# Issuing the first chunk's products of a projection among the preparations of its rows, and its table joins there too

**Profile.** One profiled execution on the slowest core, in us unless ns is written; L12 is line 12 of the kernel. 1 busy time (PEld: TensorE's weight loads), 2 busy tenths in 40 slices (PEclk: granted clock), 3 DMA queues, 4 the chain that ended last, 5 costly groups with the idle time before them and its releaser, 6 DMA issues.

```text
span 5008.7 us, 56025 instructions
## 1 busy us (share of the span) xinstructions
PE 4246.8 (85%) x18768; PEld 2562.1 (51%) x18768; DVE 2514.7 (50%) x5454; ACT 1775.8 (35%) x4676; POOL 1492.7 (30%) x1435
## 2 busy tenths in 40 slices
PE   6999999995437797678989889888898898888997
PEld 5888888884425565334434434344344343443361
DVE  3111111115632473336666666666666666666645
ACT  3111101114412364314444444444444444444433
POOL 0000000003530360103444444444344444344433
PEclk9999999996658899889999999999999999999989
DMA  8798998872157773648999999999999999999979
GB/s 265 257 320 303 304 320 278 301 244 87 72 166 269 254 227 116 222 158 371 420 421 418 413 421 405 419 418 412 421 414 412 421 406 420 419 406 418 412 297 386
DMA packets 317502, 1641.94 MB, mean 328 GB/s; under 512 B 43944, under 2 KB 85768, under 8 KB 175336
## 3 DMA queue, kind: packets, MB, share of 16 engines
q0 software_dynamic: 164720, 1168.36, 56.9%
q1 hardware_dynamic: 116576, 248.64, 14.6%
q10 hardware_dynamic: 35984, 222.30, 13.4%
HBM read 1550.39 MB, written 318.03 MB: 373 GB/s over the span
## 4 chain that ended last, share of the span: by engine, by line
DMA 29%; PE 19%; ACT 4%; issue 3%; POOL 1%; DVE 0%; DVEq 0%; POOLq 0%; SPq 0%; ACTq 0%; PEldq 0%
DMA ex_rows<-scratch_uv,ex_E 29%; PE ex_ps_y L2529 14%; PE ex_ps_q L2498 3%; PE ex_ps_t L2461 2%; ACT ex_diag L2254 1%; ACT ex_w L2246 1%; POOL ex_rows L2191 1%; ACT L2242 1%; ACT L2237 1%; ACT ex_gel L2242 0%; ACT L2213 0%; ACT L2211 0%; PE ex_ps_s L2511 0%; PE ex_ps_y L2523 0%; DVE ex_dots L2395 0%
## 5 line engine op out<-in xcount | busy, mean ns | idle before, releaser
L2529 PE MATMUL ex_ps_y<-ex_rows,ex_diag 128*128 128x512 f32 (+1 forms) x4224 | 2019.0, 613 | 313.4 <-ACT ex_diag L2254 290.8
L2395 DVE CUSTOM_DVE_ANT_0 ex_rows<-ex_rows,ex_n2u 128x1024 f32<-128x1024 f32 x1056 | 1294.2, 1226 | 938.9 <-DMA ex_rows<-scratch_uv,ex_E 922.4
L2191 POOL DMA_INDIRECT ex_rows<-scratch_uv,ex_E x1056 | 1142.4, 1082 | 1679.7 <-PE ex_ps_y L2529 1531.9
L2529 PEld LDWEIGHTS ex_ps_y<-ex_rows,ex_diag 128*128 128x128 f32 (+1 forms) x4224 | 748.4, 190 | 1476.2 <-ACT ex_diag L2254 736.8
L344 PE MATMUL pj_ps<-pj_w_hi,pj_nT 128*128 128x470 f32 x3072 | 700.2, 379 | 25.3 <-DVE pj_w_lo L233 12.6
L2242 ACT ACTIVATE ex_gel<-ex_dots 128x1 f32<-128x1 f32 x1056 | 214.0, 203 | 1354.8 <-DVE ex_dots L2395 1353.8
L344 PEld LDWEIGHTS pj_ps<-pj_w_hi,pj_nT 128*128 128x128 f32 x3072 | 580.6, 190 | 110.9 <-issue 31.1
L248 DVE COPY pj_zo<-pj_ps 128x470 f32<-128x470 f32 x96 | 61.4, 646 | 726.4 <-PE pj_ps L344 524.7
L2254 ACT ACTIVATE ex_diag<-ex_ident,ex_w 128x128 f32<-128x128 f32 x1024 | 411.1, 401 | 33.7
L344 PE MATMUL pj_ps<-pj_w_lo,pj_nT 128*128 128x470 f32 x1536 | 363.0, 378 | 0.0
L248 ACT COPY pj_zo<-pj_ps 128x470 f32<-128x470 f32 x96 | 51.9, 552 | 832.5 <-PE pj_ps L344 457.5
(11 more groups left out here) (368 smaller groups left out, 3677.1 us busy)
## 6 DMA issues: line engine op xcount, KB each, us to landing
pj_w<-in_w_in POOLq DMA_DIRECT2D x24, 1880.0 KB, 18.0
scratch_z<-pj_zo SPq DMA_DIRECT2D x192, 235.0 KB, 11.2
scratch_uv<-in_peer_u ACTq DMA_DIRECT2D x8, 4096.0 KB, 25.7
scratch_uv<-in_peer_v ACTq DMA_DIRECT2D x8, 4096.0 KB, 43.8
scratch_uv<-in_peer_u ACTq DMA_DIRECT2D x4, 8192.0 KB, 42.3
scratch_uv<-in_peer_v ACTq DMA_DIRECT2D x4, 8192.0 KB, 73.1
out_dk_s<-in_cache_dil_k ACTq DMA_DIRECT2D x8, 4088.0 KB, 44.0
out_dv_s<-in_cache_dil_v ACTq DMA_DIRECT2D x8, 4088.0 KB, 56.0
```

Source lines behind the costliest of these rows:

```text
L2191: pool.indirect_dma_start(out=rows[:, p % SLOTS, :], out_offset=None, in_=d["uv"], in_offset=bass.IndirectOffsetOnAxis(ap=E[:, turn % 4, k ...
L2395: nc.vector.tensor_tensor_reduce(out=row, in0=row, in1=n2u[:, tile % 2], scale=1.0, scalar=0.0, op0=ALU.mult, op1=ALU.add, accum_out=dots[ ...
L2529: last = nc.tensor.matmul(y[0:n, 512 * c:512 * c + 512], diag[:, p % DIAGS, 0:n], rows[:, p % SLOTS, D + 512 * c:D + 512 * c + 512], start ...
```

**Old kernel.**

| what | us |
|---|---|
| time, median of 3 runs (5003.94 to 5015.44) | 5007.52 |
| the profiled execution: its own time | 5010.36 |
| its span in the trace | 5008.7 |
| TensorE busy in the span | 4246.8 (85%) |
| VectorE busy | 2514.7 (50%) |
| ScalarE busy | 1775.8 (35%) |
| in the stretch 0 to 40 us: TensorE busy | 13.13 |
| in the stretch 40 to 80 us: TensorE busy | 26.38 |
| in the stretch 840 to 980 us: TensorE busy | 137.78 |

**Task.**

```python
n = rms_norm(x, ln1_g)
q_g, k_g, v_g, r_g, a_g, dil_qkv, q_m, gates = split_cols(n @ w_in)
kv = rms_norm(mem, mem_norm_g) @ w_mem_kv                 # memory rows
...
keep = min(window, wb + T)
return o, lse.transpose(0, 2, 1), kk[:, -keep:], vv[:, -keep:]   # caches shifted by T = 4
...
hpre = jnp.einsum('td,thkd->thk', xb, u_tab[eidx])        # peer_u
return jnp.einsum('thk,thkd->td', act, v_tab[eidx])       # peer_v
```

**Modification.** The nine steps of the first chunk are issued among the preparations: behind the turning of tile t TensorE runs the step of tile t - 1, for t from 1 to 9. The split of chunk 0 stands at tile 0, that of chunk 1 at tile 7, and the copies of the first products follow from tile 3 on. The first turn of the loop is written out for this on the three engines, and the loops begin at turn 1. The first table joins are issued at tile 5. The cache moves of a turn stand in its middle: behind the copies of the first chunk's steps (in turn 0 behind step 13) and no longer behind the joins. The squares, whose values nobody reads, go to a part of `nmT` that is written last, since `zo` now takes products early.

```diff
--- before.py
+++ after.py
@@ -108,7 +108,7 @@
         w = sb("w", [P, 2, KD, CW])
         nS = sb("nS", [P, KD, NS])
         zo = sb("zo", [P, BANKS, CW])
-        sq = zo[:].rearrange("p b c -> p (b c)")[:, 0:D]
+        sq = nmT[:, 1, :, P:2 * P]
         ps = ctx.enter_context(nc.psum_tensor("pj_ps", [P, 8, 512], fp32))
         consts_in, eps_set = sem("consts_in"), sem("eps_set")
         x_in = [sem(f"x_in{i}") for i in range(2)]
@@ -232,10 +232,10 @@
             dve.wait_ge(w_hi_done, chunk + 1)
             nc.vector.tensor_tensor(w_lo[:, slot], w[:, slot], w_hi[:, slot], ALU.subtract).then_inc(w_lo_done, 1)
 
-        def copies(eng, parity, i, copy, split):
-
-            for s in range(STEPS):
-                if s % XT == 4:
+        def copies(eng, parity, i, copy, split, steps=range(STEPS)):
+
+            for s in steps:
+                if split and s % XT == 4:
                     c = s // XT
                     split(eng, i * 2 + c + 1, (c + 1) % 2, i + (c + 1) // 2)
                 if s % 2 == parity:
@@ -259,13 +259,20 @@
 
         @block.scalar
         def _(act):
+            def join_tables(first, n):
+
+                for t, name in enumerate(("peer_u", "peer_v")):
+                    act.dma_start(d["uv"][bass.ds(first, n), t * D:(t + 1) * D], d[name][bass.ds(first, n), :]).then_inc(table_moved, 16)
+
             nc.scalar.preload_act_table_set(TABLES)
             act.wait_ge(eps_set, 1)
+            for b in range(0, BANKS, 2):
+                act.sem_inc(bank_out[b], 1)
             for t, (row, n, mem) in enumerate(tiles):
                 act.wait_ge(x_in[t % 2], 16 * (t // 2 + 1))
                 if t:
                     act.wait_ge(square_done, t)
-                nc.scalar.activation(sq[0:n, :], xin[0:n, t % 2, :], ACT.Square,
+                nc.scalar.activation(sq[0:n], xin[0:n, t % 2, :].rearrange("p (k e) -> p k e", k=KD), ACT.Square,
                                      accum_out=stat[0:n, 0, t:t + 1]).then_inc(square_done, 1)
                 act.wait_ge(square_done, t + 1)
                 nc.scalar.activation(stat[0:n, 1, t:t + 1], stat[0:n, 0, t:t + 1], ACT.Ln,
@@ -275,24 +282,32 @@
                                      scale=-0.5).then_inc(rms_done, 1)
                 if t:
                     take_hi(act, t - 1)
+                if t == 0:
+                    split_hi(act, 0, 0, 0)
+                if t == 7:
+                    split_hi(act, 1, 1, 0)
+                if t >= 3:
+                    copies(act, 0, 0, nc.scalar.copy, None, range(t - 3, t - 2))
+                if t == 5:
+                    join_tables(0, UV)
             take_hi(act, len(tiles) - 1)
-            split_hi(act, 0, 0, 0)
-            for b in range(0, BANKS, 2):
-                act.sem_inc(bank_out[b], 1)
-
-            def join_tables(first, n):
-
-                for t, name in enumerate(("peer_u", "peer_v")):
-                    act.dma_start(d["uv"][bass.ds(first, n), t * D:(t + 1) * D], d[name][bass.ds(first, n), :]).then_inc(table_moved, 16)
-
-            with act.Fori(0, DEC_B) as i:
-                join_tables(i * UV, UV)
+
+            def move_caches(i):
                 for name, wd, _ in CACHES:
                     old = d[f"cache_{name[:-1].replace('d', 'dil_')}{name[-1]}"][bass.ds(i, 1)]
                     kept = old[:, DEC_T:wd, :].rearrange("b w n -> (b w n)").rearrange("(s x) -> s x", s=P)
                     new = d[f"{name}_s"][bass.ds(i, 1)][:, 0:wd - DEC_T, :].rearrange("b w n -> (b w n)").rearrange("(s x) -> s x", s=P)
                     act.dma_start(new, kept).then_inc(cache_moved, 16)
-                copies(act, 0, i, nc.scalar.copy, split_hi)
+
+            copies(act, 0, 0, nc.scalar.copy, None, range(XT - 1, XT))
+            copies(act, 0, 0, nc.scalar.copy, split_hi, range(XT, XT + 5))
+            move_caches(0)
+            copies(act, 0, 0, nc.scalar.copy, None, range(XT + 5, STEPS))
+            with act.Fori(1, DEC_B) as i:
+                join_tables(i * UV, UV)
+                copies(act, 0, i, nc.scalar.copy, split_hi, range(XT))
+                move_caches(i)
+                copies(act, 0, i, nc.scalar.copy, split_hi, range(XT, STEPS))
             with act.Fori(DEC_B, CHUNKS // 2) as i:
                 join_tables(i * (2 * UV) - DEC_B * UV, 2 * UV)
                 copies(act, 0, i, nc.scalar.copy, split_hi)
@@ -304,6 +319,8 @@
         def _(dve):
             nc.vector.memset(eps[:], EPS).then_inc(eps_set, 1)
             dve.sem_inc(w_lo_done, 1)
+            for b in range(1, BANKS, 2):
+                dve.sem_inc(bank_out[b], 1)
             dve.wait_ge(consts_in, 48)
             for t, (row, n, mem) in enumerate(tiles):
                 dve.wait_ge(rms_done, t + 1)
@@ -315,17 +332,49 @@
                                                op0=ALU.mult, op1=ALU.mult).then_inc(xn_done, 1)
                 if t:
                     take_lo(dve, t - 1)
+                if t == 0:
+                    split_lo(dve, 0, 0, 0)
+                if t == 7:
+                    split_lo(dve, 1, 1, 0)
+                if t >= 3:
+                    copies(dve, 1, 0, nc.vector.tensor_copy, None, range(t - 3, t - 2))
             take_lo(dve, len(tiles) - 1)
-            split_lo(dve, 0, 0, 0)
-            for b in range(1, BANKS, 2):
-                dve.sem_inc(bank_out[b], 1)
-            with dve.Fori(0, CHUNKS // 2) as i:
+            copies(dve, 1, 0, nc.vector.tensor_copy, None, range(XT - 1, XT))
+            copies(dve, 1, 0, nc.vector.tensor_copy, split_lo, range(XT, STEPS))
+            with dve.Fori(1, CHUNKS // 2) as i:
                 copies(dve, 1, i, nc.vector.tensor_copy, split_lo)
             memory_copies(dve, 1, nc.vector.tensor_copy, split_lo)
 
         @block.tensor
         def _(pe):
             pe.wait_ge(consts_in, 48)
+            def product(out, rows, weights):
+                for m, (a, b) in enumerate(PARTS):
+                    for k in range(KD):
+                        last = nc.tensor.matmul(out, rows(a, k), weights(b, k), start=(m == 0 and k == 0), stop=(m == 2 and k == KD - 1))
+                last.then_inc(product_done, 1)
+
+            def quarters(bank, c):
+                for k in range(KD):
+                    for q, at in enumerate(Q_AT):
+                        last = nc.tensor.matmul(ps[q * NS:(q + 1) * NS, bank, 0:QW], nS[:, k, :], w[:, c, k, at:at + QW],
+                                                start=(k == 0), stop=(k == KD - 1), skip_group_check=True)
+                last.then_inc(product_done, 1)
+
+            def step(i, s):
+                c, t = divmod(s, XT)
+                row, n, _ = tiles[t]
+                if t == 0:
+                    pe.wait_ge(w_lo_done, i * 2 + c + 2)
+                pe.wait_ge(bank_out[s % BANKS], i * USES + s // BANKS + 1)
+                if sample(s):
+                    quarters(s % BANKS, c)
+                else:
+                    product(ps[0:n, s % BANKS, 0:CW], lambda a, k: nT[:, a, k, row:row + n], lambda b, k: (w_hi, w_lo)[b][:, c, k, :])
+                if t == XT - 1:
+                    pe.wait_ge(product_done, i * STEPS + s + 1)
+                    pe.sem_inc(w_used, 1)
+
             for t, (row, n, mem) in enumerate(tiles):
                 pe.wait_ge(xn_done, t + 1)
                 for h in range(2):
@@ -336,36 +385,16 @@
                                                    xn[0:n, t % 2, P * (4 * h + k):P * (4 * h + k + 1)],
                                                    ident[0:n, 0:n])
                     last.then_inc(halves_done, 1)
+                if 1 <= t <= XT:
+                    if t == XT:
+                        pe.wait_ge(nS_out, 2)
+                    step(0, t - 1)
             pe.wait_ge(lo_out, 2 * len(tiles))
-
-            def product(out, rows, weights):
-                for m, (a, b) in enumerate(PARTS):
-                    for k in range(KD):
-                        last = nc.tensor.matmul(out, rows(a, k), weights(b, k), start=(m == 0 and k == 0), stop=(m == 2 and k == KD - 1))
-                last.then_inc(product_done, 1)
-
-            def quarters(bank, c):
-                for k in range(KD):
-                    for q, at in enumerate(Q_AT):
-                        last = nc.tensor.matmul(ps[q * NS:(q + 1) * NS, bank, 0:QW], nS[:, k, :], w[:, c, k, at:at + QW],
-                                                start=(k == 0), stop=(k == KD - 1), skip_group_check=True)
-                last.then_inc(product_done, 1)
-
-            pe.wait_ge(nS_out, 2)
-            with pe.Fori(0, CHUNKS // 2) as i:
+            for s in range(XT, STEPS):
+                step(0, s)
+            with pe.Fori(1, CHUNKS // 2) as i:
                 for s in range(STEPS):
-                    c, t = divmod(s, XT)
-                    row, n, _ = tiles[t]
-                    if t == 0:
-                        pe.wait_ge(w_lo_done, i * 2 + c + 2)
```

(29 more changed lines are left out.)

**Outcome.** The edit cost 0.64% of the run time.

The changed kernel takes 5042.19 us (median, 5038.58 to 5043.47) against 5009.22 us (5003.94 to 5015.44) of the kernel before in the same comparison: a ratio of 1.0064, 95% interval 1.0047 to 1.0082. It is slower by 33 us. The profiled execution has a span of 5041.8 us, against 5008.7 us.

What follows compares the result with a forecast made beforehand. The prediction took TensorE to set the pace of the projection once it has weights, and of the loop. 11 us at the start and 2 us from the cache moves made 13 us together: 4994 us, range 4984 to 5004.

Steps and rivals of the forecast that it cites:

- The first chunk's products among the preparations win 11 us: Start of the projection: nine products put between row-tile turnings bring the second chunk from 107.35 us to 96 us, 11 us.
- the forecast 96 us: Second chunk's start: about 94 us from TensorE's products, slow start and turnings, plus some 2 us for the last tile's halves.
- The first weights were put at 21 us: Start: both first weight loads, issued at about 2 us, land 18.7 us later, so by about 21 us.
- ten turnings at 1.94 us: Start, from about 29 us: TensorE's ten row-tile turnings of 1.94 us each, counted within about 65 us of work.
- Nothing of that is given back later, as the loop is TensorE's: Loop after the start: the 11 us won at the start are kept, because TensorE sets the loop's pace.
- the 4.5 us: Cache moves: the most they can win, the wait for low weight halves after the first 8.1 us of 12.6 us.
- Moving the cache moves half a turn spreads the transfers and wins 2 us: Loop turns: cache moves half a turn behind the joins spread the transfers; 2 us taken of 4.5 us possible.
- The other side: Joins at the sixth tile share DMA engines, ScalarE is held at mid-turn moves; waits of 3 to 5 us, about 5008 us.

**Why the prediction was wrong.**

The main cause of the measured outcome: the cache moves, put into the middle of each turn, start at the same moment as the reload of one of the two weight slots, and their runs (contiguous stretches) of 32,704 bytes keep that reload from the DMA engines. It lands after 40.3 to 42.7 us in turns 1 to 7 of the loop, where 33.8 to 37.5 us was measured before and some 36 us, by estimate, is what TensorE can bear. With seven waits of 6 us on average (42.3 us together) and a slow restart behind each, the chunks after the first take 50.4 us longer, against 21.3 us won at the start. With the moves put back behind the joins and the rest of the change kept, the kernel took 4991.7 us; with the moves in mid-turn as the only change, 5065.5 us against 5012.2 us.

Step by step:

- *The first chunk's products among the preparations win 11 us.* The direction was right, and the size was half of what it is: the second chunk starts at 86.0 us and not at the forecast 96 us, 21.3 us earlier than before. Two terms were mis-sized. The first weights were put at 21 us, from the landing of 18.7 us that the DMA view gives for the pair of loads; in the changed kernel the first landed after 14.0 us and the second after 18.5 us, and ScalarE could split the first at 15.54 us, so that the products began at 26.5 us and not at 29 us. And ten turnings at 1.94 us were counted; between products, with TensorE busy without a gap, a turning of a prompt tile took 1.03 to 1.04 us.
- *Nothing of that is given back later, as the loop is TensorE's.* The start's gain was kept where the moves stayed behind the joins (4991.7 us, 20.5 us under the kernel before), but the reason failed: the loop was not TensorE's with room to spare. The slot 0 reload of turns 1 to 7 had landed after 33.8 to 37.5 us, with room for about 36 us, and three of these had already made TensorE wait. This could be read before: those waits are the 4.5 us that the prediction took for the most that the moves could win, and ScalarE had waited 1.70 us for these weights at 229.71 us and 18.81 us for a store just ahead of that.
- *Moving the cache moves half a turn spreads the transfers and wins 2 us.* This step failed in its sign, and it is what made the forecast of 4994 us wrong by 48 us. Before, the moves stood in ScalarE's queue behind 8 MB of joins. When the reload of 283.75 us was issued, the two smallest had landed, the last landed 34 us after that (issue at 260.42 us, 57.7 us to landing), and the reload 37.5 us after it. In the changed kernel all six start with the reload; the last is issued some 3 us behind it and lands 37.2 us after that in the median turn, so some 41 us after the reload, and the reload lands with it.
- *The other side: joins at the sixth tile and ScalarE held at the moves cost a few waits of 3 to 5 us, 5008 us.* The cost was of this kind but neither of these. In mid-turn ScalarE issued all six moves in 4 us (175.39 to 179.53 us), and the joins at the sixth tile left the start 21.3 us ahead. What waited was the reload, through the DMA engines.

The slow restart is part of the price. A windows view of TensorE's wait of 7.3 us in turn 1 and of what follows it (stretch, length, busy times and counts, granted clock, DMA share, GB/s):

```profile
219.00:226.00 7.00, 0.00 (x0) 0.00 (x0) 4.13 (x2) 3.74 (x3) 0.88 (x1) 0.79 0.81 300
226.00:229.00 3.00, 2.93 (x8) 2.51 (x9) 1.30 (x3) 0.00 (x0) 0.00 (x0) 0.50 1.02 413
229.00:232.00 3.00, 3.00 (x14) 2.62 (x13) 0.00 (x0) 0.00 (x0) 0.00 (x0) 0.85 1.02 319
232.00:260.00 28.00, 28.00 (x132) 24.71 (x131) 5.92 (x4) 4.90 (x4) 0.00 (x0) 1.00 0.98 319
```

During the idle stretch the granted clock falls to a mean of 0.79. The first eight matmuls behind it run at 0.50, the 1.2 GHz level, and take 3.50 us; after a chunk that TensorE can follow at once, eight such matmuls take 1.95 us.

Why the moves delay the reload was tested by their runs alone. With the two largest moves cut into runs of 8,176 bytes, issued at the same place and with the same bytes, the reload landed after 15.7 to 26.4 us and the kernel took 4992.3 us. The Trainium skill, DMA: Bandwidth & Descriptors, section on queues, rings and completion order, says that each DMA engine takes turns between its queues and switches only when a whole packet is through. The trace agrees: in turn 2 the packets of the moves' queue had 38 KB on average in the changed kernel and 7.9 KB with the shorter runs, beside weight packets of 5.2 KB in both, and the reload took 40.3 us and 22.6 us.

**What to carry to other kernels.**

Before moving a bulk copy, list the loads with a deadline that will start beside it, and measure how much room each has, because a loop that an engine seems to bound can be at the edge of being bound by a load: here the loads took 33.8 to 37.5 us with room for about 36 us. A copy in runs of 32,704 bytes starved a load in rows of 1,880 bytes that started with it. Issuing the copy once that load had landed, or cutting it into runs of 8,176 bytes, cured that (both gave 4992 us), but runs of 2,044 bytes clogged the queue and held the issuing engine for 31 to 38 us. Where a change joins two parts, price them apart: here one won 21 us and the other lost 50 us.

**What the runs showed of the hardware.**

- The length of a copy's runs decided what another queue got. The same 4,088 KB move took 37.2 us in runs of 32,704 bytes and 88.7 us in runs of 2,044 bytes (median landings), and the weight load beside them 40 to 43 us and 16 to 24 us. Beside runs of 8,176 bytes the weight load took 16 to 26 us, and the moves of a turn were through 20 us later (60.9 us and not 40.4 us after the load's issue, in the one turn compared).
- A queue can hold its issuer: with the runs of 2,044 bytes a single move kept ScalarE 30.95 us in issuing. In the kernel before, the first move behind the joins did so for 18.24 us, and the two joins ahead of it for 0.54 and 0.53 us.
- Eight turnings of a 128-row tile took 1.94 us from a standing TensorE and 1.03 to 1.04 us between products.
